# First and last tile reworked, and the norm's squares added in pairs on VectorE ahead of TensorE

## The chip, the cores and the metric

The kernel runs on all 8 cores of one Trainium2 chip. Each core computes one of the 8 sequences of the batch by itself, with its own copy of the weights' addresses; the cores exchange nothing. The metric is the device time of the slowest core in microseconds, over several runs.

## The reference

Two layers (DEPTH 2) over x of 2048 tokens by 1024 channels per sequence. What is computed in each:

```python
h = rmsnorm(x, norm_mix_gain[i])          # y = x * rsqrt(mean(x*x) + 1e-6) * gain
z = h @ w_in[i]                           # 1024 -> 3072, split in nine parts
y_a = rglru_group(...)                    # conv of width 4, two gates, linear recurrence over time
y_b = hgrn2_group(...)                    # gated recurrence with 64x64 states, in chunks of 64
y_c = shortconv_group(...)                # b * conv3(c * v)
x = x + concatenate([y_a, y_b, y_c]) @ w_out[i]
x = x + conv_ffn(rmsnorm(x, norm_ffn_gain[i]), ...)   # 1024 -> 2 x 2816, conv3, silu(g) * u, -> 1024
gate = sigmoid(x @ ple_w_gate[i])
x = x + gate * (p[i] @ ple_w_proj[i])
```

and at the very end `rmsnorm(x, final_norm_gain)`. So a token passes two norms of 1024 channels in each layer, and a final one.

## The kernel before

x lies transposed in SBUF for the whole run: 128 partitions by 8 blocks of channels by 2048 tokens, in fp32 (`x_res`). The work is cut in tiles of 512 tokens: four tiles of layer 0 and the same four of layer 1, numbered t = 0 to 7. The weights stream through 12 SBUF slots (`wbf`) in the order in which TensorE uses them; POOL issues a load as soon as TensorE has read what the slot held (`STREAM`, `w_read`). The first load waits for the sixth of the eight x blocks of tile 0. SP loads x, and it waits for `X1_AT` evictions of tile 0 (`s_ev`) before it issues the 2 MB load of tile 1. At the end SP writes each scaled block of 128 channels by 512 tokens with a DMA of its own.

Each engine is in order and follows an order written out by hand: `PE_SEQ`, `ACT_SEQ` and `DVE_SEQ` hold one letter per step, `unfold` turns each letter into (step, tile, number), and `PE_IN` and `ACT_IN` say in which order the 24 input projections I of a tile are computed and evicted. Between the orders only semaphores act.

The steps that matter here, for tile t:

- The mixer norm: `MS` squares the eight blocks of x on ScalarE into `hyM` in bf16, `MN` multiplies the eight blocks by a matrix of 1/1024 on TensorE and so sums over the channels, `MR` takes log and exp(-0.5 x) on ScalarE, `MH` scales x on VectorE into `hyM`.
- The FFN norm is the same with `FS`, `FN`, `FR` and `FH` in `hyF`. It follows the output projections `O`, whose results VectorE adds to x.
- `I` are input projections, `G` the RG gates, `S`, `T`, `N`, `P`, `X` and `H` the HGRN2 steps, `R` the sum of squares of the RG part. `KG` (kg, qgp, kd) are VectorE's products for the HGRN2 keys, `RE` the chunk recurrence, `RN` the RG scan.
- `U` is one pair of up projections (16 matmuls), followed by a convolution, SiLU and product; `D` are down projections.
- `PG` and `PP` are the gate and the ple projection of one output block. Before them `HP` copies x to bf16 on ScalarE (into `a_buf`, so only after all of `D`), then `PGS` takes the sigmoid and VectorE multiplies and adds.
- `ZS`, `ZN`, `ZR` and `ZX` are the final norm, as squares, sum, rsqrt and scaling, of tokens of layer 1.

While VectorE and ScalarE work on one tile's mixer, TensorE runs `D` of the tile before, and input projections of the tile run among the up projections of the tile before. `take` makes a TensorE group wait until its PSUM bank was read: the mixer has banks 0 to 2 (`accM`), the FFN 3 to 6 (`accF` and `po`).

## Time and profile before

| | us |
|---|---|
| median of 3 runs | 1676.51 |
| lowest, highest run | 1675.72, 1754.82 |
| the profiled execution | 1674.37 |
| its span on the slowest core | 1673.3 |
| TensorE busy | 1620.7 |
| VectorE busy | 1275.1 |
| ScalarE busy | 1095.8 |

The profile is of one execution. Its span runs from the first to the last instruction on the slowest core; the spans of the eight cores lie between 1670.3 and 1673.3 us. A busy TensorE counts from a matmul's start to its modelled end, so starts that follow one another show the pace better than the duration of one. Idle time stands ahead of the instruction that ends it, with what released it. The granted clock of TensorE (PEclk) is a share of 2.4 GHz; 0.50 is 1.2 GHz.

### The profile page before, as it was taken

Reading aid. Unit: us, or ns where it says so; the run is one execution under the profiler, and the core shown is the slowest. Engines: PE = TensorE matmul, PEld = TensorE weight load, DVE = VectorE, ACT = ScalarE, POOL = GpSimd, SP = SyncE. Lnnn points to the kernel's source line nnn. Section 1 sums busy time; section 2 is a strip of 40 time slices with the busy share of each in tenths; the row PEclk is TensorE's granted clock in tenths of the full one; section 3 lists DMA queues with packets and bytes.
Section 4 is the critical chain, followed back from the end, with each engine's and each line's share of the span. In section 5 each row is a group of like instructions: output and inputs, shape, how many; then the busy total and the mean of one; then the engine's idle time right before and its main releaser. Section 6 shows DMA issues by size and latency. Waiting matters only on the chain.

```text
span 1673.3 us, 29061 instructions; the slowest of 8 cores (1670.3 to 1673.3 us)
## 1 busy us (share of the span) xinstructions
PE 1620.7 (97%) x9008; PEld 758.1 (45%) x9008; DVE 1275.1 (76%) x2231; ACT 1095.8 (65%) x2064; POOL 505.9 (30%) x950
## 2 busy tenths in 40 slices
PE   6789999999999999999999999999999999999996
PEld 2344444444444454444444444444444444444442
DVE  4496788578985889767896688857897488978954
ACT  4857685667765686657856568666685576865634
POOL 3112333323332233323333233332333233333330
PEclk9889999999999999999999999999999999999999
DMA  9979999999999999999999999999999999999994
GB/s 161 181 129 138 153 119 179 163 161 153 120 140 167 144 144 123 148 163 152 134 127 154 151 155 128 128 162 153 152 125 137 160 152 148 138 186 162 164 177 99
DMA packets 146706, 248.08 MB, mean 148 GB/s; under 512 B 15872, under 2 KB 51328, under 8 KB 146560
## 3 DMA queue, kind: packets, MB, share of 16 engines
q0 software_dynamic: 137248, 229.04, 94.7%
q1 hardware_dynamic: 9312, 17.18, 3.8%
...
## 4 chain that ended last, share of the span: by engine, by line
PE 90%; DVE 3%; DMA 3%; ACT 2%; issue 1%; SPq 0%; DVEq 0%; ACTq 0%; POOLq 0%
PE ps_accF L405 42%; PE ps_accM L405 28%; PE ps_po L405 20%; DMA sb_x_res<-x 2%; DVE sb_fbuf L875 1%; DMA sb_wbf<-w 1%; ACT sb_fbuf L614 1%; DVE sb_hyM L875 0%; ACT sb_rA L614 0%; DVE sb_x_res L875 0%; ACT sb_a_buf L614 0%; DVE sb_rU L1040 0%; ACT sb_hyM L614 0%; ACT L610 0%; DVE sb_x_res L872 0%
## 5 line engine op out<-in xcount | busy, mean ns | idle before, releaser
L1134 POOL DMA_DIRECT2D sb_wbf<-w x928 | 494.7, 534 | 1123.0 <-PE ps_accF L405 516.5
L875 DVE SCALAR_TENSOR_TENSOR sb_fbuf<-sb_fbuf,sb_par 128x512 bf16<-128x512 bf16 x704 | 481.6, 746 | 61.3 <-ACT sb_fbuf L614 60.9
L405 PE MATMUL ps_accF<-sb_a_buf,sb_wbf 128*128 128x512 bf16 x1920 | 437.0, 379 | 4.8 <-DVE sb_x_res L872 1.6
L405 PE MATMUL ps_accF<-sb_hyF,sb_wbf 128*128 128x512 bf16 x1408 | 318.4, 379 | 0.2 <-ACT sb_fbuf L614 0.2
L405 PE MATMUL ps_po<-sb_hyF,sb_wbf 128*128 128x512 bf16 x1408 | 318.3, 379 | 0.0
L405 PE MATMUL ps_accM<-sb_hyM,sb_wbf 128*128 128x512 bf16 x1344 | 311.6, 380 | 6.4 <-DVE sb_hyM L875 3.7
L405 PEld LDWEIGHTS ps_accF<-sb_a_buf,sb_wbf 128*128 128x128 bf16 x1920 | 183.5, 98 | 227.3 <-issue 14.9
L405 PEld LDWEIGHTS ps_accF<-sb_hyF,sb_wbf 128*128 128x128 bf16 x1408 | 137.5, 98 | 166.1 <-issue 2.0
L405 PEld LDWEIGHTS ps_po<-sb_hyF,sb_wbf 128*128 128x128 bf16 x1408 | 137.4, 98 | 165.8 <-issue 1.3
L405 PEld LDWEIGHTS ps_accM<-sb_hyM,sb_wbf 128*128 128x128 bf16 x1344 | 130.6, 98 | 166.0 <-issue 14.0
L614 ACT ACTIVATE sb_fbuf<-sb_fbuf 128x512 bf16<-128x512 bf16 x176 | 109.9, 627 | 55.9 <-DVE sb_fbuf L875 54.8
L614 ACT ACTIVATE sb_fbuf<-ps_accF 128x512 bf16<-128x512 f32 x176 | 97.8, 593 | 58.7 <-PE ps_accF L405 58.1
L610 ACT ACT_TABLE_LOAD x97 | 124.5, 1283 | 2.7 <-PEq L209 1.1
L614 ACT ACTIVATE sb_fbuf<-ps_po 128x512 bf16<-128x512 f32 x176 | 97.5, 591 | 34.8 <-PE ps_po L405 34.6
L872 DVE TENSOR_TENSOR sb_a_buf<-sb_fbuf 128x512 bf16<-128x512 bf16 x176 | 72.3, 420 | 37.5 <-ACT sb_fbuf L614 33.4
L405 PE MATMUL ps_accM<-sb_kk,sb_wbf 128*128 128x512 bf16 x384 | 94.0, 379 | 1.2 <-DVE sb_kk L875 1.2
L872 DVE TENSOR_TENSOR sb_x_res<-sb_x_res,ps_accF 128x512 f32<-128x512 f32 x96 | 65.2, 680 | 25.6 <-PE ps_accF L405 24.5
L614 ACT ACTIVATE sb_fbuf<-ps_po,sb_par 128x512 bf16<-128x512 f32 x88 | 60.6, 689 | 32.0 <-DVE sb_a_buf L872 31.8
L614 ACT ACTIVATE sb_fbuf<-ps_accF,sb_par 128x512 bf16<-128x512 f32 x88 | 60.7, 690 | 30.8 <-DVE sb_a_buf L872 30.7
L879 DVE TENSOR_SCALAR sb_fbuf<-sb_fbuf,sb_par 128x512 bf16<-128x512 bf16 x176 | 61.9, 351 | 17.3 <-ACT sb_fbuf L614 11.2
L872 DVE TENSOR_TENSOR ps_accF<-sb_a_buf,ps_accF 128x512 f32<-128x512 bf16 x32 | 22.2, 694 | 67.9 <-PE ps_accF L405 67.8
L614 ACT ACTIVATE sb_hyF<-sb_x_res 128x512 bf16<-128x512 f32 x64 | 39.5, 628 | 47.6 <-DVE sb_x_res L872 47.2
...
## 6 DMA issues: line engine op xcount, KB each, us to landing
...
sb_wbf<-w POOLq DMA_DIRECT2D x128, 192.0 KB, 4.9
sb_wbf<-w POOLq DMA_DIRECT2D x128, 160.0 KB, 4.7
...
sb_x_res<-x SPq DMA_DIRECT2D x3, 2048.0 KB, 18.8
...
```

The costliest lines, as they stand in the source:

```text
L405: return e.matmul(out, lhsT, rhs, start=start, stop=stop, skip_group_check=skip)
L610: e.preload_act_table_set(name)
L614: return e.activation(out=out, in_=in_, func=func, **kw)
L872: return e.tensor_tensor(out=out, in0=in0, in1=in1, op=op)
L875: return e.scalar_tensor_tensor(out=out, in0=in0, scalar=scalar, in1=in1, op0=op0, op1=op1)
L879: return e.tensor_scalar(out=out, in0=in0, scalar1=s1, scalar2=None, op0=op0)
L1134: e.dma_start(out=wbf[sl][:, 0:n], in_=src).then_inc(s_wld[sl], 16)
```

## The change

The squares of a norm go to fp32, into four slots (`sqM`, `sqF`) that lie over the memory of `hyM` and `hyF`. VectorE adds them in pairs and rounds each sum to bf16 (`MA`, `FA`: four additions per norm), and TensorE sums four blocks instead of eight. Eight squares pass through four slots, so the squares of blocks 4 and 6 wait for the second and the third addition. This holds for the 8 mixer and the 8 FFN norms; the final norm keeps its eight bf16 squares.

In the first tile, the mixer takes its banks from five (0 to 4), the first three input projections are computed side by side, block by block of x, and `X1_AT` is 5. In the last tile, `HP` writes to `hyF` and waits for the up projections only; gate and ple projections, products, final norm and output are done for 256 tokens at a time (`PGL`, `PPL`, `PGSL`, `ZSL`, `ZNL`, `ZRL`, `ZXL`), each gate weight serving both halves. All three orders are written anew.

```diff
-X1_AT = 10
+X1_AT = 5
+HT = TT // 2
+Z_BANK = (7, 2)
+SQ_SLOT = (0, 1, 2, 3, 1, 2, 1, 2)
...
-        MBANK[_t, _name, _i] = len(MGI) % 3
+        MBANK[_t, _name, _i] = _n0 % 5 if _t == 0 else (len(MGI) - _n0) % 3
...
         def MN(t, s):
             pst = take(MBANK[t, "MN", 0], s_mrs, 2 * t + 1)
-            for k in range(KC):
-                e.wait_ge(s_msq, 8 * t + k + 1)
-                i_ = mm(pst[:], onesD[:], hyM[:, k, :], k == 0, k == KC - 1)
+            for a in range(4):
+                e.wait_ge(s_mad, 4 * t + a + 1)
+                i_ = mm(pst[:], onesD[:], sumM[a], a == 0, a == 3)
             i_.then_inc(s_mg, 1)
...
+        def first_three():
+            ns = in_first(3)
+            pst = {}
+            for k in range(KC):
+                e.wait_ge(s_hyM, k + 1)
+                for a, n in enumerate(ns):
+                    if k == 0:
+                        pst[a] = take(MBANK[0, "I", n], s_ev, ev(0, n))
+                    w = weights(0, G_IN(n)) if k == 0 else wbf[QI[0, G_IN(n)] % NW]
+                    wv = w[:, 0:1024].rearrange("p (k n) -> p k n", k=8)
+                    i_ = mm(pst[a][:], wv[:, k, :], hyM[:, k, :], k == 0, k == KC - 1)
...
+        def PGL(t, i):
+            n, cols = i % KC, slice(HT * (i // KC), HT * (i // KC) + HT)
+            w = weights(t, G_PG(n)) if i < KC else wbf[QI[t, G_PG(n)] % NW]
...
         def MS(t, k):
...
-            i_ = act(hyM[:, k, :], x_res[:, k, tile_slice(t)], AF.Square)
+            if k in (4, 6):
+                e.wait_ge(s_mad, 4 * t + k // 2)
+            i_ = act(sqM[:, SQ_SLOT[k], :], x_res[:, k, tile_slice(t)], AF.Square)
...
         def HP(t, k):
-            e.wait_ge(s_fg, FGI[t, "D", KC - 1])
-            act(a_buf[:, 8 + k, :], x_res[:, k, tile_slice(t)], AF.Copy)._wait_ge(
+            e.wait_ge(s_fg, FGI[t, "D", KC - 1] if t < NTL - 1 else FGI[t, "U", 43])
+            act(a_buf[:, 8 + k, :] if t < NTL - 1 else hyF[:, k, :], x_res[:, k, tile_slice(t)], AF.Copy)._wait_ge(
...
+        def MA(t, a):
+            if a == 0 and t > 0:
+                e.wait_ge(s_mg, MGI[t - 1, "MN", 0])
+            if a > 0:
+                e.wait_ge(s_mad, 4 * t + a)
+            tt(sumM[a], sqM[:, SQ_SLOT[2 * a], :], sqM[:, SQ_SLOT[2 * a + 1], :], ALU.add)._wait_ge(
+                s_msq, 8 * t + 2 * a + 2).then_inc(s_mad, 1)
...
+        for i in range(2 * KC):
+            k, at = i % KC, TT * (NT - 1) + HT * (i // KC)
+            e.wait_ge(s_zx, 8 * (NT - 1) + i + 1)
+            e.dma_start(out=out_d[128 * k:128 * k + 128, at:at + HT], in_=x_res[:, k, at:at + HT]).then_inc(s_out, 16)
```

How the orders move, at three places. The first is VectorE around the mixer norm of tile 1, while tile 0 is in its mixer; `sb_kg`, `sb_qgp`, `sb_Sbf<-sb_kg` and `sb_eGl` are one step `KG`, and the additions are `sb_sum<-sb_hyM` and `sb_hyM<-sb_hyM`. Before:

```order
L981 SCALAR_TENSOR_TENSOR sb_kg<-sb_kk,sb_fbuf 128x512
L875 SCALAR_TENSOR_TENSOR sb_qgp<-sb_qgp,sb_hyF 128x512
L872 TENSOR_TENSOR sb_Sbf<-sb_kg,sb_hyF 128x512
L987 COPY sb_eGl<-sb_hyF 128x8
L872 TENSOR_TENSOR sb_Pm<-ps_accM,sb_cbf 128x512 x2
L875 SCALAR_TENSOR_TENSOR sb_hyM<-sb_x_res,sb_par,sb_rsM 128x512 x6
L872 TENSOR_TENSOR sb_Pm<-ps_accM,sb_cbf 128x512 x2
L875 SCALAR_TENSOR_TENSOR sb_cb<-sb_uM,sb_par,sb_rC 128x512 x2
L875 SCALAR_TENSOR_TENSOR sb_hyM<-sb_x_res,sb_par,sb_rsM 128x512
```

and now:

```order
L959 TENSOR_TENSOR sb_Pm<-ps_accM,sb_cbf 128x512 x2
L959 TENSOR_TENSOR sb_sum<-sb_hyM 128x512
L959 TENSOR_TENSOR sb_hyM<-sb_hyM 128x512 x2
L1082 SCALAR_TENSOR_TENSOR sb_kg<-sb_kk,sb_fbuf 128x512
L962 SCALAR_TENSOR_TENSOR sb_qgp<-sb_qgp,sb_hyF 128x512
L959 TENSOR_TENSOR sb_Sbf<-sb_kg,sb_hyF 128x512
L1088 COPY sb_eGl<-sb_hyF 128x8
L959 TENSOR_TENSOR sb_hyM<-sb_hyM 128x512
L1082 SCALAR_TENSOR_TENSOR sb_kg<-sb_kk,sb_fbuf 128x512
```

The additions stand ahead of and between the last two KG steps, which before were done first; the scaling (`sb_hyM<-sb_x_res`) follows them, four in a row and then one, where before six and then one stood ahead of the recurrence.

The second is ScalarE at the same place (`sb_hyM<-sb_x_res` are the squares, `sb_vtok` the last two evictions of tile 0). Before:

```order
L614 ACTIVATE sb_hyF<-sb_fbuf 128x512
L614 ACTIVATE sb_fbuf<-sb_fbuf,sb_der 128x512
L614 ACTIVATE sb_hyM<-sb_x_res 128x512 x5
L614 ACTIVATE sb_vtok<-ps_accM 128x4x128
L614 ACTIVATE sb_hyM<-sb_x_res 128x512 x3
L614 ACTIVATE sb_vtok<-ps_accM 128x4x128
L614 ACTIVATE sb_rsM<-ps_accM,sb_eps_t 128x512
```

and now:

```order
L676 ACTIVATE sb_fbuf<-sb_fbuf,sb_der 128x512
L676 ACTIVATE sb_hyM<-sb_x_res 128x512 x4
L676 ACTIVATE sb_cb<-sb_uM 128x512
L676 ACTIVATE sb_ccv<-sb_ccv 128x2x2
L676 ACTIVATE sb_vtok<-ps_accM 128x4x128
L676 ACTIVATE sb_hyM<-sb_x_res 128x512 x2
L676 ACTIVATE sb_vtok<-ps_accF 128x4x128
L676 ACTIVATE sb_hyM<-sb_x_res 128x512 x2
L676 ACTIVATE sb_rsM<-ps_accM,sb_eps_t 128x512
```

The squares now stand in groups of four, two and two, with an addition of VectorE to be waited for at the fifth and the seventh, and the same evictions between them.

The third is the end of TensorE's order (`sb_a_buf,sb_wbf` or `sb_hyF,sb_wbf` the gate, `sb_kk` the ple projection, `sb_onesD` the final norm). Before:

```order
L405 MATMUL ps_accF<-sb_kk 128x512 x4
L405 MATMUL ps_po<-sb_kk 128x512 x2
L405 MATMUL ps_accF<-sb_a_buf,sb_wbf 128x512 x16
L405 MATMUL ps_po<-sb_kk 128x512 x2
L405 MATMUL ps_po<-sb_hyM,sb_onesD 128x512 x8
```

and now:

```order
L419 MATMUL ps_accF<-sb_hyF,sb_wbf 128x256 x8
L419 MATMUL ps_po<-sb_kk 128x256 x2
L419 MATMUL ps_accF<-sb_hyF,sb_wbf 128x256 x8
L419 MATMUL ps_po<-sb_kk 128x256 x4
L419 MATMUL ps_po<-sb_hyM,sb_onesD 128x256 x8
L419 MATMUL ps_po<-sb_kk 128x256 x2
L419 MATMUL ps_accM<-sb_hyM,sb_onesD 128x256 x8
```

All groups are half as wide, and the sum of the first half stands between the last two ple projections.

## Rows read from the trace of the kernel before

**Rows 1.** Page, parts 1 and 2: busy us and share, instructions; busy tenths in 40 slices.

```profile
PE 1620.7 (97%) x9008; PEld 758.1 (45%) x9008; DVE 1275.1 (76%) x2231; ACT 1095.8 (65%) x2064; POOL 505.9 (30%) x950
...
PE   6789999999999999999999999999999999999996
```

**Rows 2.** PE timeline: start, us, engine, line, operands, count, idle before and releaser.

```profile
126.84 1.89 PE L405 MATMUL ps_po<-sb_hyF,sb_onesD 128*128 128x512 bf16 x8
...
128.57 1.89 PE L405 MATMUL ps_accM<-sb_hyM,sb_wbf 128*128 128x512 bf16 x8
```

**Rows 3.** PE timeline of the first 120 us.

```profile
18.33 4.03 PE L405 MATMUL ps_accM<-sb_hyM,sb_wbf 128*128 128x512 bf16 x8 [3.66 <-DVE sb_hyM L875]
...
62.76 3.74 PE L405 MATMUL ps_accM<-sb_wbf,sb_hyM 128*128 128x128 bf16 x64
...
72.74 2.66 PE L405 MATMUL ps_accM<-sb_hyM,sb_onesD 128*128 128x512 bf16 x5 [6.25 <-ACT sb_hyM L614]
...
112.60 0.59 PE L405 MATMUL ps_accM<-sb_cb,sb_wbf 128*128 128x512 bf16 x2
```

**Rows 4.** ACT timeline around the squares of tile 1.

```profile
71.97 2.71 ACT L614 ACTIVATE sb_hyM<-sb_x_res 128x512 bf16<-128x512 f32 x5 [4.44 <-DMA sb_x_res<-x]
```

**Rows 5.** DVE timeline around the scaling of tile 1.

```profile
79.22 4.05 DVE L875 SCALAR_TENSOR_TENSOR sb_hyM<-sb_x_res,sb_par,sb_rsM 128x512 bf16<-128x512 f32 x6
```

**Rows 6.** DMA issues in 44 to 56 us: count, KB each, median us to landing.

```profile
sb_x_res<-x SPq DMA_DIRECT2D x1, 2048.0 KB, 26.1
```

**Rows 7.** DVE lines by form: count, busy us, mean ns of one, idle before.

```profile
L872 DVE TENSOR_TENSOR sb_uM<-sb_uM,sb_cb 128x512 f32<-128x512 f32 x16 | 11.1, 692 | 17.5 <-ACT sb_cb L614 17.1
...
L875 DVE SCALAR_TENSOR_TENSOR sb_x_res<-sb_x_res,sb_par,sb_rsM 128x512 f32<-128x512 f32 x32 | 22.2, 744 | 3.4 <-ACT sb_rsM L614 3.4
...
L875 DVE SCALAR_TENSOR_TENSOR sb_fbuf<-sb_fbuf,sb_eGl,ps_accM 128x64 f32<-128x64 f32 x168 | 37.8, 274 | 2.0
```

**Rows 8.** Windows, sum of seven stretches, down projection to recurrences, one per tile.

```profile
sum 235.00, PE 233.28 PEld 113.87 DVE 219.30 ACT 140.92 POOL 77.08; mean PE 33.33 PEld 16.27 DVE 31.33 ACT 20.13 POOL 11.01
```

**Rows 9.** The two weight loads that POOL issued at 13.2 and 13.8 us.

```profile
DMA to landing us min/median/max: 6.5/7.5/8.4
```

**Rows 10.** Weight loads issued from 22.8 to 30.6 us.

```profile
L1134 POOL DMA_DIRECT2D sb_wbf<-w x5: 528/531/536, 22.9 to 30.5; - x5
...
DMA to landing us min/median/max: 15.2/15.6/16.6
```

**Rows 11.** The eleven weight loads issued from 30.5 to 50.8 us.

```profile
DMA to landing us min/median/max: 14.7/15.4/19.2
```

**Rows 12.** Windows: stretch, length, busy us of each engine, PEclk, DMA share, GB/s.

```profile
72.00:80.00 8.00, 6.30 (x28) 2.22 (x28) 1.99 (x4) 7.69 (x17) 0.00 (x0) 0.50 1.09 179
```

**Rows 13.** ACT lines by form, columns as for DVE.

```profile
L614 ACT ACTIVATE sb_rsM<-ps_po,sb_eps_t 128x512 f32<-128x512 f32 x4 | 2.7, 682 | 0.6 <-PE ps_po L405 0.6
...
L614 ACT ACTIVATE sb_fcar<-sb_fbuf 128x4 bf16<-128x4 bf16 x176 | 36.6, 208 | 0.0
```

**Rows 14.** PE timeline of the last gate projections.

```profile
1637.26 5.75 PE L405 MATMUL ps_accF<-sb_a_buf,sb_wbf 128*128 128x512 bf16 x16 [0.87 <-DVE sb_x_res L872]
...
1654.19 3.61 PE L405 MATMUL ps_accF<-sb_a_buf,sb_wbf 128*128 128x512 bf16 x16 [0.23 <-DVE sb_x_res L872]
```

**Rows 15.** ACT timeline, the table load after the last square.

```profile
1660.63 1.28 ACT L610 ACT_TABLE_LOAD   x1
```

**Rows 16.** DVE timeline, the last scalings.

```profile
1663.38 5.39 DVE L875 SCALAR_TENSOR_TENSOR sb_x_res<-sb_x_res,sb_par,sb_rsM 128x512 f32<-128x512 f32 x8 [3.43 <-ACT sb_rsM L614]
```

**Rows 17.** The output issues of SP from 1663 us on.

```profile
L1163 SPq DMA_DIRECT2D out<-sb_x_res x8: 332/360/757, 1664.2 to 1668.9; - x8
...
DMA to landing us min/median/max: 2.7/3.3/4.4
```

**Rows 18.** The last weight load, issued by POOL at 1631.40 us.

```profile
DMA to landing us min/median/max: 16.9/16.9/16.9
```

**Rows 19.** Waits of PE from 140 to 1440 us: total us, times, longest.

```profile
PE ps_accM L405 <- DVE sb_Sbf L1026: 0.2, 1, 0.2
```

More of the change, by code:

```diff
@@ L107, in unfold @@
     for c in "".join(seq.split()):
-        kind, per = kinds[c]
+        kind, per, *first = kinds[c]
         q = seen[c] = seen.get(c, -1) + 1
-        out.append((kind, q // per, q % per))
+        out.append((kind, q // per + sum(first), q % per))
     return out
 PE_IN = """
-ambcuswvxjlkdfehgtiqprno
-mabcuwvxstjldkferhigqpno
-abcmuwvxtsjhkdleigfqpnor
-cbauvwxstjlmdkeghfqpiron
-abcmvuwxstjlkehdgifqropn
-abcvuwxtsmjlkefdgrpqhnoi
-bacuwvsmxtjkldfeiphgronq
-acuvbmwxjtslkdefqhgrionp
+abcskvujlwmtrfexdqigphno
+muabwxcvstjldkehrfoiqpgn
+buacvwmxsthkjedlifnqogrp
+acbuwvxstmjldekqigfnporh
+bamcvuwxtslekjdnhirqfgpo
+avbcuwxmtsjlkefgqdphroin
+abcuwmvsxjtklfedhpironqg
+uavbmwcxsjtldkfeqhirgpon
 """.split()
 ACT_IN = """
-ambucsvjlkdefhgtiqprno
-mabcuvstjkldefrhigpqno
-abcmuvstjhkldefigqpnor
-bcauvstjmldkehgqfpinro
-abcmvustjlkehdigfqrnpo
-abcvutsmjlkedgfprhqnio
-bacuvmstjkledfiphrgnoq
-acuvbmjtslkdfeqhrignpo
+bacsukvljmtredfqgphion
+muabcvstdjlkefrhoiqpng
+buacvmsthkjeldifnoqgpr
+abcuvstmjlkdeqgifpnhro
+bamcvutslekjdhnrqifgpo
+avbucmstjlkefqgdphrnoi
+abcumvsjtkldfehpirogqn
+uavbmcsjtldkefqrhigpno
 """.split()
@@ L198, in weights_of @@
         return [G_DN(n, 2 * hf), G_DN(n, 2 * hf + 1)]
-    if kind == "PG":
+    if kind == "PG" or kind == "PGL" and s < KC:
         return [G_PG(s)]
@@ L313, in _build @@
     s_mrs = sem("m_rstd")
+    s_mad = sem("m_pair_sum")
+    s_fad = sem("f_pair_sum")
     s_hyM = sem("m_normed")
@@ L385, in ev, with in_first @@
         return EVI[t, n]
-    def in_first(t):
-        return ord(PE_IN[t][0]) - ord("a")
+    def in_first(count):
+        return [ord(c) - ord("a") for c in PE_IN[0][:count]]
     def in_last(t):
@@ L1159, in sp_program @@
                         in_=x_d[:, TT * i:TT * i + TT].rearrange("(k p) t -> p k t", p=128)).then_inc(s_xin[i], 16)
-        for i in range(NT):
+        for i in range(NT - 1):
             for k in range(KC):
```

165 lines of the change are left out of this document (121 added, 44 removed), and 4 rows, old and new, of tables (ACT_KINDS, DVE_KINDS).

## The prediction

> **What bounds the kernel now.** I read the page first. TensorE is busy 1620.7 of 1673.3 us, and 9 tenths or more in every slice but the first three and the last: between the ends the matmuls themselves are the time, and only the ends hold idle TensorE time [rows 1]. What a matmul costs in that middle is seen from two starts: the eight matmuls of a norm begin at 126.84 and the next group at 128.57, so eight take 1.73 us, 0.216 us each [rows 2].
>
> The start is next. TensorE begins the first projection at 18.33, ends tile 0's projections at about 66.5 (62.76 + 3.74) and then waits 6.25 us for the squares of tile 1 [rows 3]. ScalarE says why: it stood idle 4.44 us for the load of x and squared from 71.97 [rows 4]. That 2 MB load took 26.1 us [rows 6], so it was issued at about 45.8. VectorE then scales tile 1 from 79.22 [rows 5], and the output projection of tile 0 begins at 112.60 [rows 3].
>
> The end: TensorE leaves the gate and ple projections at about 1658 (1654.19 + 3.61 [rows 14]), then come a table load at 1660.63, log, exp, eight scalings of 0.67 us from 1663.38 (5.39 us), and the last output lands 4.4 us after its issue at 1668.9 [rows 14 to 17]. The profiled execution took 1674.37 us, 1.1 over its span; the median of the three runs is 2.1 us above that, so I add 2.1 to a sum made on the profile.
>
> **The change, part by part.** *Norms.* Every mixer norm and FFN norm issues 4 matmuls for 8. Of 16 such norms the mixer norms of tiles 0 and 1 lie where TensorE idles anyway; the other 14 lie in the full middle: 14 x 4 x 0.216 = 12.1 us less. Both ends: 16 x 4 x 0.216 = 13.8 if all count, 0 if another engine takes their place.
>
> The price is 64 additions on VectorE. None of this form is in the trace. An fp32 product of two 128x512 tiles takes 0.692 us [rows 7], which is nearest; bounds are the 0.27 of a 64-column step, which is mostly fixed cost, and the 0.744 of a scaling. So 64 x 0.69 = 44 us, on an engine busy 1275 us in all. In the seven stretches from the down projection to the recurrences, where VectorE is fullest, it works 219.3 of 235 us, which leaves 2.2 us in each [rows 8]. The new order puts three additions at most of each tile in such a stretch (the FFN ones, among the O additions) and the mixer's ones ahead of it, among the FFN steps. Three cost 2.1 us: just covered. I take 0, with an upper bound of 8 us. The squares now write fp32. An fp32 output of this size takes 0.68 us with a bias operand [rows 13] and the bf16 squares are 0.54 apart [rows 4]: at worst 0.14 x 128 = 18 us on an engine busy 1096 of 1673; I take 0.
>
> *First tile.* The squares of blocks 4 and 6 reuse slots that VectorE must have summed. Squares 6 and 7 now follow the third addition (0.7 later), and the fourth stands ahead of the last matmul (0.7), less what was hidden: the first scaling is 1.2 us later, 17.4. The interleaved start needs three weights instead of one. The third lands at 13.8 + 8.4 = 22.2 [rows 9]. Then 21 of 24 matmuls remain, 4.5 us, so three groups are done at 26.8 to 27.0. Before, they were done at 26.3. So the interleaving gains nothing here: 0.7 us lost, as the weights and not the scalings come last.
>
> The x load now follows the fifth eviction instead of the tenth. In the new order that is the seventh group on TensorE, at about 34: 11.5 us earlier, landing at about 60. But it takes its bandwidth from the weights. Eleven weights issued from 30.5 to 50.8 land between 45.7 and 70.0, 2.4 us apart, while x loads [rows 10, 11]; the five issued from 22.9 to 30.5 land from 39.5 to 45.7, 1.55 us apart [rows 10], and TensorE wants one per 1.73. Moved up, the slow stretch falls inside the projections of tile 0: weights 13 to 20 land from 41 to 60, the 24th at about 66, and TensorE ends them at about 69 instead of 66.5. ScalarE, in order, evicts the last SILU groups at 66 to 67, loads a table (1.3), does two exps and can square from about 69.7 instead of 71.97. Of these 2.2 us the longer chain takes all: the additions that squares 4 and 6 wait for, and, in the order, three VectorE steps of kg (2.0 us) between the third addition and the fourth. The scaling of tile 1 starts at about 79.3, as before. Behind it VectorE does two scalings fewer ahead of the recurrence, so the RG norm comes 1 us sooner, but four projections follow it instead of three: O0 starts at about 113.2, 0.6 later. Last, in tile 0 only 7.33 us of matmuls (four I and a G) stand between the FFN norm and U0, where 11.2 stood, and they must hide a table load (1.28), log and exp behind the gate sigmoids, and 8 scalings of 0.67. From the end of O7 I count 7.5 us to the first scaling and 12.9 to the last, where U0's eighth matmul could run at 11.9: U0 stalls about 1 us. Sum for the start: 1.6 us lost. Bounds: 6 us gained (the whole 6.25 wait goes), 6 lost.
>
> *Last tile.* The gate projection reads its copy of x as each block is ready and not after all of D. That would take 2.3 us off the slow first 16 matmuls (5.75 us for 3.45 [rows 14]), but half-width groups ask for a gate weight every 1.1 us, and the eighth is issued at 1631.40 and lands 16.9 us later, 1648.3 [rows 18]. So the eighth half group ends at 1649.2, then 8 gate groups of 0.88 and 7 ple groups of 0.22 follow: 1657.8, the time at which the last gate group ends today. A 256-column matmul isn't in the trace; between 0.108 (half) and 0.216 I take 0.11.
>
> From that point, T, today 15.5 us pass to the end. Afterwards: ple 13 and 14, the norm of the first half and ple 15, 1.5; table load, log and exp of the first half end at T+2.6. For half widths I interpolate: ScalarE 0.68 at 512 and 0.21 at 4 columns give 0.44; VectorE 0.744 at 512 and 0.274 at 64 give 0.48, 0.40 apart [rows 7, 13]. Five squares, one matmul, log and exp: T+5.5. Eight scalings of 0.40: T+8.8. SP needs 0.36 us [rows 17] and a wait for each of 16 issues, some 0.45 apart from T+3.1: the last at T+9.8, so SP and not VectorE paces the output. Landing, as today 3.3 to 4.4 [rows 17]: T+13.1 to 14.2. Gain 1.3 to 2.4, I take 1.8 (bounds -2 and 5). The Trainium skill, "DMA: Bandwidth & Descriptors", section "Anatomy of one DMA", has about 2.0 us fixed and bytes/436e3 us on top; by it a 128 KB transfer lands 0.3 us sooner than a 256 KB one and splitting buys little. The rows say 3.3 us for the median of 256 KB, and by them the sum stands.
>
> **Sum:** 12.1 - 1.6 + 1.8 = 12.3 us. 1674.4 - 12.3 = 1662.1 profiled, 1664.2 as a median.
>
> **Rivals.** *The early x load does pay (0.17).* If the weights suffer less than 2.4 us each, squares start by 66, the wait of 6.25 goes, and with a tail at its better bound the ends give 6 + 4: 1676.5 - 22 = 1654. For it: ScalarE and VectorE are both idle before 72. Against: the weights' spacing.
>
> *The clock falls in the first tile (0.07).* The granted clock is at 0.50, 1.2 GHz, from 72 to 80 us, after TensorE had gone idle at 66.5 [rows 12]. If gaps between late weights bring it down by weight 17, eight groups take 3.4 instead of 1.7 to 2.4 us: about 10 us lost, total gain 2: 1674. The Trainium skill, "DMA: Bandwidth & Descriptors", section "Issuing engines are not separate DMA queues", says that DMAs of all issuing engines share the same 16 DMA engines and interleave; by that the load must slow the weights, and the trace agrees (1.55 against 2.4 us).
>
> *The norms were no bound (0.06).* Where the chain O, square, sum, rsqrt, scaling was just covered, 4 matmuls less are 4 less of cover, the change gives no time, only the tail: 1675. Against: TensorE has no wait over 0.2 us from 140 to 1440 [rows 19].
>
> *VectorE becomes the bound, slower (0.06).* VectorE works in order; if the additions delay the O additions that free the three banks, or the recurrences, each is paid in full. Place: from the down projection to O7 of each tile. It decides once more than the 2.2 us spare in a stretch is asked for. Price: all 64 at 0.61 apart are 39 us, less 12.1: 1676.5 + 27 = 1703; half of them, 1684.
>
> **Numbers.** Forecast 0.64, the four rivals 0.36. Range 1655 to 1674: it holds the forecast with the bounds of start, tail and hidden additions, and the near parts of the rivals; left out are the slower case and half the better one. 2% is 33.5 us, about what a measurement of this kernel can tell from no change; all gains together (13.8 + 6 + 5) stay under it. Even VectorE's full price is 1.6%. Faster by over 2%: 0.03; within: 0.95; slower: 0.02.
>
> **What would show it.** Norm groups of four matmuls with no gap before the next: 12 us right. TensorE's first projection near 18.3 with three groups done near 27; x issued near 34 and landed near 60; gaps among the projections at 51 to 66; the scaling of tile 1 near 79. At the end, gate groups waiting for weights until 1648 minus what came before; a last issue by SP after VectorE's last scaling. Wrong, if waits of TensorE on VectorE appear between 140 and 1440, if the start moves by more than 4 us, or if the clock is at half before tile 0's projections end.

## The result and the profile after

The changed kernel takes 1661.14 us (median of 4 runs, 1660.87 to 1662.70), the kernel before 1676.12 beside it: a ratio of 0.9918 with a 95% interval of 0.9906 to 0.9931, so 13.7 us less (11.6 to 15.8). By the 2% bound that is no change. The forecast of 1664.2 was 3 us too high and the range held the time. The profiled execution took 1662.70 us, with a span of 1661.7 on core 4, for 1674.37 and 1673.3 before. In some executions of any of these kernels the cores of a die, or pairs of them, show a lower granted clock and take over 20 us longer, so the experiments are compared by dies that show none of it as well as by whole runs.

The page of the changed kernel, parts 1 and 2 (columns as in [rows 1]):

```profile
PE 1605.6 (97%) x9032; PEld 761.1 (46%) x9032; DVE 1317.2 (79%) x2319; ACT 1113.7 (67%) x2094; POOL 504.3 (30%) x950
...
PE   5879999999999999999999999999999999989996
```

TensorE is 15.1 us less busy, VectorE 42.1 us busier (64 additions at 0.688, less than that where they overlap) and ScalarE 17.9, of which 15.4 are 12 more table loads, 109 of 1.28 us for 97. Neither engine made TensorE wait in the middle for more than 0.8 us in all. TensorE's waits from 140 to 1430 us (in total, times, longest):

```profile
PE ps_accM L419 <- ACT sb_rC L676: 0.3, 1, 0.3
PE ps_accF L419 <- DVE sb_hyF L962: 0.3, 1, 0.3
PE ps_accM L419 <- ACT sb_au L676: 0.2, 1, 0.2
```

A norm in the middle, in TensorE's timeline (columns as in [rows 2]), with the group that follows it:

```profile
317.55 0.38 PE L419 MATMUL ps_po<-sb_kdT,sb_onesD 128*128 128x512 bf16 x1
317.76 0.81 PE L419 MATMUL ps_po<-sb_hyF,sb_onesD 128*128 128x512 bf16 x3
318.41 1.89 PE L419 MATMUL ps_accF<-sb_a_buf,sb_wbf 128*128 128x512 bf16 x8
```

Four matmuls, 0.86 us from start to start and no gap, where eight took 1.73 [rows 2]. This was the first step of the prediction.

The start, TensorE again:

```profile
18.03 0.59 PE L419 MATMUL ps_accM<-sb_hyM,sb_wbf 128*128 128x512 bf16 x1 [2.56 <-DVE sb_hyM L962]
19.03 0.59 PE L419 MATMUL ps_accM<-sb_hyM,sb_wbf 128*128 128x512 bf16 x1 [0.41 <-DMA sb_wbf<-w]
21.67 0.58 PE L419 MATMUL ps_accF<-sb_hyM,sb_wbf 128*128 128x512 bf16 x1 [2.05 <-DMA sb_wbf<-w]
...
63.05 1.95 PE L419 MATMUL ps_accF<-sb_wbf,sb_hyM 128*128 128x128 bf16 x32 [0.42 <-ACT sb_sgg L676]
...
70.99 0.38 PE L419 MATMUL ps_accM<-sb_sum,sb_onesD 128*128 128x512 bf16 x1 [1.68 <-ACT sb_vtok L676]
...
72.64 0.59 PE L419 MATMUL ps_accM<-sb_hyM,sb_onesD 128*128 128x512 bf16 x1 [1.07 <-DVE sb_hyM L959]
...
75.13 0.58 PE L419 MATMUL ps_accM<-sb_hyM,sb_onesD 128*128 128x512 bf16 x1 [1.90 <-DVE sb_hyM L959]
...
112.90 0.59 PE L419 MATMUL ps_accM<-sb_cb,sb_wbf 128*128 128x512 bf16 x2 [1.03 <-ACT sb_uM L676]
...
139.62 0.38 PE L419 MATMUL ps_accF<-sb_hyF,sb_wbf 128*128 128x512 bf16 x1 [0.28 <-DVE sb_hyF L962]
140.28 2.21 PE L419 MATMUL ps_accF<-sb_hyF,sb_wbf 128*128 128x512 bf16 x9 [0.29 <-DVE sb_hyF L962]
```

The interleaved groups wait for their third weight, as foreseen. The wait of 6.25 us before the sum of tile 1 [rows 3] has become one of 1.68, 1.07 and 1.90, and yet O0 begins at 112.90 where it began at 112.60. ScalarE and VectorE show what stands in between (same columns, ScalarE's line first):

```profile
67.47 2.17 ACT L676 ACTIVATE sb_hyM<-sb_x_res 128x512 f32<-128x512 f32 x4
```

```profile
71.81 0.69 DVE L959 TENSOR_TENSOR sb_hyM<-sb_hyM 128x512 bf16<-128x512 f32 x1 [1.44 <-ACT sb_hyM L676]
72.42 0.68 DVE L1082 SCALAR_TENSOR_TENSOR sb_kg<-sb_kk,sb_fbuf 128x512 bf16<-128x512 f32 x1
...
74.30 0.69 DVE L959 TENSOR_TENSOR sb_hyM<-sb_hyM 128x512 bf16<-128x512 f32 x1
...
77.21 2.74 DVE L962 SCALAR_TENSOR_TENSOR sb_hyM<-sb_x_res,sb_par,sb_rsM 128x512 bf16<-128x512 f32 x4 [0.34 <-ACT sb_rsM L676]
```

The squares start 4.5 us sooner than in [rows 4], with no wait for x; the scaling only 2.0 us sooner than in [rows 5]: additions and the steps of kg take the rest.

The last tile holds something that the prediction did not name. TensorE's waits from 1430 us to the end, in total, times, longest:

```profile
PE ps_accF L419 <- DMA sb_a_buf<-w: 4.2, 1, 4.2
PE ps_accF L419 <- DMA sb_wbf<-w: 2.8, 7, 0.8
PE ps_accF L419 <- ACT sb_a_buf L676: 1.7, 4, 0.6
```

The first ple group of tile 6 is the one that waits. It stands behind all eight O groups and two gate groups, as in the kernel before, and TensorE reaches it at 1487.5, 18.1 us after the start of O0, where it took 18.9. But its weights come only at 1491.7. GpSimd's timeline, and behind it the same place in the kernel before:

```profile
1467.73 0.53 POOL L1252 DMA_DIRECT2D sb_wbf<-w  x1 [0.55 <-PE ps_accF L419]
1472.60 0.70 POOL L1260 DMA_DIRECT2D sb_a_buf<-p  x1 [4.35 <-issue]
1473.30 0.56 POOL L1262 DMA_DIRECT2D sb_a_buf<-w  x1
1473.85 2.65 POOL L1252 DMA_DIRECT2D sb_wbf<-w  x5
```

```profile
1482.76 0.70 POOL L1142 DMA_DIRECT2D sb_a_buf<-p  x1 [2.51 <-PE ps_accF L405]
1483.45 0.56 POOL L1144 DMA_DIRECT2D sb_a_buf<-w  x1
1484.01 0.55 POOL L1134 DMA_DIRECT2D sb_wbf<-w  x1
1486.59 1.06 POOL L1134 DMA_DIRECT2D sb_wbf<-w  x2 [2.03 <-issue]
```

The program has GpSimd wait there for the end of the down projection. Before, it issued the load 0.7 us after that end (O0 begins at 1482.04), here 3.2 us after it (O0 begins at 1469.39). So some 2.5 of the 4.35 us are a wait for nothing that the profile shows ("issue"). Such a standing of GpSimd, 2.0 to 3.7 us long elsewhere, comes about every 200 us in both kernels; before, it fell behind the ple load and here ahead of it. Its cause is open. The rest of the lateness is a landing of 18.2 us after issue for 16.7 before, and the 0.8 us by which TensorE came sooner.

The wait costs more than its own length. The stretch from O0 to the first up projection of tile 7 in the changed kernel and in the kernel before, and the microseconds right behind the wait (columns as in [rows 12]):

```profile
1469.39:1508.67 39.28, 34.26 (x149) 14.59 (x148) 24.63 (x38) 19.24 (x30) 10.78 (x20) 0.96 1.09 168
1491.70:1493.70 2.00, 1.97 (x6) 0.76 (x7) 1.30 (x3) 0.00 (x0) 0.00 (x0) 0.66 1.14 176
1493.70:1497.00 3.30, 3.30 (x12) 1.32 (x11) 2.13 (x4) 2.60 (x3) 0.00 (x0) 0.69 1.07 167
```

```profile
1482.04:1517.48 35.44, 33.83 (x154) 14.51 (x152) 24.13 (x37) 20.00 (x31) 10.78 (x20) 1.00 1.10 185
```

TensorE had done nothing for 4.2 us, and then its granted clock lay at 0.50, 1.2 GHz, from about 1492.5 to 1495.5 us; six of the eight cores show such a fall in this stretch. The stretch takes 3.8 us longer although its norm is 0.86 shorter: 4.7 us lost on the slowest core, of which 3.5 are waits and some 1.2 slower matmuls. Over the eight cores it takes 34.3 to 39.4 us (median 36.9) for 35.0 to 35.7 (35.5) before, so the median core loses 2.3. The two cores with the longest stretch, 4 and 5, are also the two with the longest spans.

The tail, in the timelines of ScalarE and SP, and the page's line on the last outputs (count, KB each, median us to landing):

```profile
1648.66 1.28 ACT L672 ACT_TABLE_LOAD   x1
```

```profile
1651.56 8.46 SPq L1286 DMA_DIRECT2D out<-sb_x_res  x16
```

```profile
out<-sb_x_res SPq DMA_DIRECT2D x16, 128.0 KB, 2.0
```

From the end of the down projection (1627.2 for 1636.4) to the end of the span it is 34.5 us for 36.9: 2.4 less; in the medians of the eight cores 33.4 for 36.6. But from the last table load to the end it is 13.0 us here against 12.7 in the profiled core before [rows 15], and over eight cores 12.4 to 13.1 against 11.6 to 12.7: the part behind the load won nothing. The load only stands closer to the down projection.

### The profile page after: what moved, and what is told of

Same layout as the page of the kernel before. It is cut to its first block, busy times and chain, and to the rows that moved or that the text cites. A ratio compares the mean times of both kernels' runs of the same rounds, so it can differ in the third digit from the quotient of the medians.

```text
span 1661.7 us, 29299 instructions; the slowest of 8 cores (1657.6 to 1661.7 us)
## 1 busy us (share of the span) xinstructions
PE 1605.6 (97%) x9032; PEld 761.1 (46%) x9032; DVE 1317.2 (79%) x2319; ACT 1113.7 (67%) x2094; POOL 504.3 (30%) x950
## 4 chain that ended last, share of the span: by engine, by line
PE 90%; DMA 4%; ACT 3%; DVE 2%; issue 1%; SPq 0%; POOL 0%; DVEq 0%; ACTq 0%; POOLq 0%
PE ps_accF L419 43%; PE ps_accM L419 26%; PE ps_po L419 21%; DMA sb_wbf<-w 2%; DMA sb_a_buf<-w 1%; ACT L672 1%; DMA sb_x_res<-x 0%; ACT sb_hyF L676 0%; DVE sb_rU L962 0%; DVE sb_x_res L962 0%; DVE sb_hyF L962 0%; ACT sb_rA L676 0%; ACT sb_hyM L676 0%; ACT sb_rI L676 0%; ACT sb_gg L676 0%
## 5 line engine op out<-in xcount | busy, mean ns | idle before, releaser
L419 PE MATMUL ps_accF<-sb_a_buf,sb_wbf 128*128 128x512 bf16 x1856 | 420.9, 379 | 2.1 <-DMA sb_wbf<-w 2.0
L419 PE MATMUL ps_accF<-sb_hyF,sb_wbf 128*128 128x512 bf16 (+1 forms) x1536 | 335.3, 370 | 3.3 <-ACT sb_a_buf L676 1.4
L419 PE MATMUL ps_accM<-sb_hyM,sb_wbf 128*128 128x512 bf16 x1280 | 299.2, 382 | 4.7 <-DVE sb_hyM L962 2.6
L419 PEld LDWEIGHTS ps_accF<-sb_a_buf,sb_wbf 128*128 128x128 bf16 x1856 | 177.6, 98 | 215.6 <-issue 11.2
L419 PEld LDWEIGHTS ps_accF<-sb_hyF,sb_wbf 128*128 128x128 bf16 x1536 | 149.4, 98 | 173.4 <-issue 8.6
L419 PEld LDWEIGHTS ps_accM<-sb_hyM,sb_wbf 128*128 128x128 bf16 x1280 | 124.5, 98 | 155.9 <-issue 12.7
L676 ACT ACTIVATE sb_hyF<-sb_x_res 128x512 f32<-128x512 f32 (+1 forms) x72 | 44.1, 627 | 78.4 <-DVE sb_x_res L959 61.6
L419 PE MATMUL ps_accM<-sb_kk,sb_wbf 128*128 128x512 bf16 x360 | 87.5, 379 | 0.0
L676 ACT ACTIVATE sb_fbuf<-ps_accF,sb_par 128x512 bf16<-128x512 f32 x88 | 60.6, 689 | 33.6 <-DVE sb_a_buf L959 33.4
L676 ACT ACTIVATE sb_hyM<-sb_x_res 128x512 f32<-128x512 f32 (+2 forms) x104 | 57.7, 590 | 19.5 <-PE ps_accM L419 8.6
## 6 DMA issues: line engine op xcount, KB each, us to landing
out<-sb_x_res SPq DMA_DIRECT2D x24, 256.0 KB, 10.2
sb_a_buf<-w POOLq DMA_DIRECT2D x7, 512.0 KB, 12.8
```

Source lines behind the costliest of these rows:

```text
L419: return e.matmul(out, lhsT, rhs, start=start, stop=stop, skip_group_check=skip)
L676: return e.activation(out=out, in_=in_, func=func, **kw)
```

## The experiments

Beside the ratio of whole runs each run has a second figure: the median span of the four cores of a die, over those dies whose cores all show a granted clock of 0.986 or more, less the same of the kernel before on that chip, with a 95% interval. For the changed kernel it is -13.2 us (1658.7 against 1671.9, the latter from one execution). Runs 1 to 4, 5 to 8, 9 to 11 and 12 were made on four chips, each beside the kernel before but none beside the changed kernel. So a difference from the changed kernel is one between two chips, and one of about 1 us is no proven difference.

| run | edit | ratio (95%) | us against before, by dies |
|---|---|---|---|
| 1 | x load after the tenth eviction | 0.9923 (0.9910 to 0.9936) | -12.8 (-14.5 to -12.0) |
| 2 | first three groups plain | not used | -13.2 (-14.2 to -12.5) |
| 3 | each sum matmul twice | 0.9985 (0.9972 to 0.9998) | -2.4 (-4.3 to -1.3) |
| 4 | each addition twice | not used | +10.2 (9.5 to 11.3) |
| 5 | full-width tail | none | -11.6 (-12.8 to -10.8) |
| 6 | before, x load early | none | -3.2 (-4.5 to -2.6) |
| 7 | norms of tiles 0, 1 whole | none | -14.0 (-15.2 to -13.0) |
| 8 | first ple group later | none | -10.0 (-12.2 to -7.8) |
| 9 | output from two queues | 0.9916 (0.9904 to 0.9929) | -12.6 (-14.1 to -11.6) |
| 10 | edits 1 and 7 | 0.9910 (0.9897 to 0.9923) | -13.4 (-14.3 to -13.0) |
| 11 | edit 8, ple load further back | 0.9912 (0.9897 to 0.9928) | -13.2 (-14.4 to -12.4) |
| 12 | edits 7 and 9, early table | 0.9908 (0.9886 to 0.9929) | -14.9 (-16.4 to -12.0) |

**Run 3, the middle.**

```diff
             for a in range(4):
                 e.wait_ge(s_mad, 4 * t + a + 1)
-                i_ = mm(pst[:], onesD[:], sumM[a], a == 0, a == 3)
+                mm(pst[:], onesD[:], sumM[a], a == 0, False)
+                i_ = mm(pst[:], onesD[:], sumM[a], False, a == 3)
```

(and the same in FN)

> The changed kernel with every matmul of a mixer or FFN norm issued twice, so that TensorE works eight matmuls per norm as in the kernel before, while the squares and the additions stay as changed (the sum in the bank is doubled, which is wrong by a factor and right in time). Theory A (TensorE's time is the middle's time): 14 norms in the full stretch cost 14 x 4 x 0.216 = 12.1 us, all 16 at most 13.8: a ratio of 0.999 to 1.000, the gain gone. Theory B (the norms are no bound, the gain comes from the ends): 0 to 2 us more, 0.992 to 0.993.

Measured: 10.8 us more by dies, 11.2 by the ratios. Theory A holds: with TensorE's matmuls back and all else as changed, four fifths of the gain are gone. Over 56 matmuls in 14 norms that is 0.19 to 0.20 us each, a little under the 0.216, and the ratio of 0.9985 is just under the 0.999 expected.

**Run 4, the price on VectorE.**

```diff
+            tt(sumM[a], sqM[:, SQ_SLOT[2 * a], :], sqM[:, SQ_SLOT[2 * a + 1], :], ALU.add)._wait_ge(
+                s_msq, 8 * t + 2 * a + 2).then_inc(s_mad_first, 1)
             tt(sumM[a], sqM[:, SQ_SLOT[2 * a], :], sqM[:, SQ_SLOT[2 * a + 1], :], ALU.add)._wait_ge(
-                s_msq, 8 * t + 2 * a + 2).then_inc(s_mad, 1)
+                s_mad_first, 4 * t + a + 1).then_inc(s_mad, 1)
```

(and the same in FA)

> The changed kernel with each of the 64 additions on VectorE done twice, the second waiting for the first: some 0.7 us x 64 = 45 us more on VectorE, now busy 1317 of 1662 us. Theory A (the additions are hidden): 0 to 4 us more, a ratio of 0.992 to 0.994. Theory B (VectorE has little left where the additions stand, so that the change pays for some of them and further ones cost in full): 15 to 45 us more, 1.001 to 1.019. In between, the price per addition tells how much of them the change itself already pays.

Measured: 23.4 us more than the changed kernel by dies. So 64 more additions, 43 us of VectorE, cost 0.37 us apiece: in between the theories. TensorE on core 5 from 140 to 1450 us, the changed kernel's core 5 from 140 to 1430 behind it, and the largest group of waits in the first stretch:

```profile
140.00:1450.00 1310.00, 1295.69 (x7224) 608.60 (x7223) 1087.62 (x1885) 892.72 (x1687) 411.10 (x771) 1.00 0.96 145
```

```profile
140.00:1430.00 1290.00, 1288.67 (x7219) 608.47 (x7219) 1055.75 (x1838) 894.96 (x1691) 410.90 (x772) 1.00 1.02 147
```

```profile
PE ps_accF L421 <- DVE sb_a_buf L961: 9.0, 7, 2.7
```

Nearly the same number of matmuls takes 20 us longer, at an unchanged clock, and TensorE idles 14.3 us for 1.3. Of this 9.0 us are paid once a tile, seven times, where the down projection waits for the last gate products, ahead of which the next tile's mixer additions stand on VectorE; the rest lies in shorter waits and in a wider spacing of the matmuls. In the first two tiles the median core begins O0 1.4 us later than in the changed kernel and the first up projection 3.3 us later (on core 5 it is 5.6 and 7.6). That VectorE can turn the change into a loss was right as a mechanism: 64 additions cost no such waits and 128 do. The doubled addition also makes each norm's own chain of squares and sums longer, and the run does not tell that from VectorE being full.

**Runs 1, 6, 7 and 10, the start.**

```diff
-X1_AT = 5
+X1_AT = 10
```

Run 6 is the reverse of it, in the kernel before. Run 7:

```diff
-            for a in range(4):
-                e.wait_ge(s_mad, 4 * t + a + 1)
+            for k in range(KC if t < 2 else 0):
+                e.wait_ge(s_msq, 8 * t + k + 1)
+                i_ = mm(pst[:], onesD[:], hyM[:, k, :], k == 0, k == KC - 1)
+            for a in range(4 if t >= 2 else 0):
+                e.wait_ge(s_mad, 4 * (t - 2) + a + 1)
...
-            i_ = act(sqM[:, SQ_SLOT[k], :], x_res[:, k, tile_slice(t)], AF.Square)
+            i_ = act(sqM[:, SQ_SLOT[k], :] if t >= 2 else hyM[:, k, :], x_res[:, k, tile_slice(t)], AF.Square)
...
```

(and `MA` makes no additions for tiles 0 and 1)

> The changed kernel with the load of x for tile 1 put back behind the tenth eviction. Theory A (the early load is worth little, because the sum, the steps of kg and the recurrence of tile 1 stand behind it): the load is issued about 10 us later (near 46 us) and lands near 72, the squares of tile 1 start near 72 instead of 67.5, the first scaling of tile 1 comes near 81 to 82 instead of 77.2, and the output projection of tile 0 starts 1 to 4 us later than 112.9: a ratio to the kernel before of 0.993 to 0.994. Theory B (the early load carries the change): 8 us or more come back, 0.997 or above. Theory C (the start is bounded by the weights alone): no difference, 0.992.

> The kernel before with one edit alone: the load of x for tile 1 after the fifth eviction and not after the tenth. Theory A (the load is not what the start waits for once the projections and what follows them are counted): 0 to 1.5 us less, a ratio of 0.999 to 1.000; TensorE's wait of 6.25 us before the first squares' matmul gets shorter, but what stands between the last projection and the output projection of tile 0 stays about 46 us. Theory B (the wait of 6.25 us is the load's and is paid in full): 4 to 6 us less, 0.9965 to 0.9975.

> The changed kernel with the mixer norms of tiles 0 and 1 as they were: eight bf16 squares, eight matmuls, no additions; the other fourteen norms stay changed. TensorE idles in both places. Theory A (the additions lie on the path there: a chain of squares, additions and steps of kg stands before the first scaling): the first scaling is 0.8 us earlier, that of tile 1 about 2 us, and 1 to 3 us less in all, a ratio of 0.990 to 0.9912. Theory B (weights and recurrences set both places): no difference, 0.992.

> The changed kernel with both edits at once: the mixer norms of tiles 0 and 1 in eight bf16 squares and eight matmuls, and the load of x for tile 1 behind the tenth eviction. Alone the first edit gave 0.5 to 1 us, the second cost about 1 us, and in the kernel before the early load alone was worth 3 to 4 us. Theory A (the additions before the first scaling of tile 1 took what the early load brings, so that without them it is worth 3 to 4 us again): this run is 3 to 4 us slower than the one with the norms whole and x early, some 2 us slower than the changed kernel. Theory B (the load's worth hangs on the order of the groups, not on the additions): about 1 us slower than the one with the norms whole, level with the changed kernel.

Medians over the undisturbed cores of each profiled execution, us:

| kernel | x issued | x lands | projections end | squares | O0 | projections' end to O0 |
|---|---|---|---|---|---|---|
| before | 45.6 | 71.2 | 66.2 | 71.3 | 111.5 | 45.1 |
| before, x early (6) | 31.0 | 54.5 | 66.6 | 67.5 | 108.0 | 41.6 |
| changed | 35.7 | 59.8 | 67.0 | 67.5 | 113.1 | 46.0 |
| x late (1) | 42.4 | 66.6 | 66.7 | 67.2 | 112.8 | 46.1 |
| norms whole (7) | 36.2 | 60.0 | 67.5 | 68.0 | 111.1 | 43.9 |

In the kernel before, the load of x held up the squares, and its early issue alone gives 3.2 us: less than theory B and more than theory A of run 6, a miss of both. It costs the projections 0.4 us. In the changed kernel the squares stand behind the projections, a table load and two exps, not behind x. Even behind the tenth eviction, which the new order brings 3 us forward, x lands just in time, so run 1 is within 0.4 us of the changed kernel by dies (0.8 by the ratios): theory C, or the lowest edge of A; B falls. A's times did not come: 46 for the issue, 72 for landing and squares, 81 to 82 for the scaling (77.0 measured). Run 6's TensorE, core 5, against the changed kernel's: no additions stand between, and O0 comes 4.0 us earlier than in [rows 3].

```profile
68.60 2.45 PE L405 MATMUL ps_accM<-sb_hyM,sb_onesD 128*128 128x512 bf16 x5 [1.70 <-ACT sb_hyM L614]
...
108.64 0.59 PE L405 MATMUL ps_accM<-sb_cb,sb_wbf 128*128 128x512 bf16 x2
```

Run 7 says how much of this is the additions. Its TensorE, core 5:

```profile
69.93 3.31 PE L419 MATMUL ps_accM<-sb_hyM,sb_onesD 128*128 128x512 bf16 x8 [1.68 <-ACT sb_vtok L679]
...
109.95 0.59 PE L419 MATMUL ps_accM<-sb_cb,sb_wbf 128*128 128x512 bf16 x2 [0.88 <-ACT sb_uM L679]
```

Eight matmuls run through in 3.3 us where the four waited for additions from 70.99 to 75.7. From the projections' end to O0 it is 2.1 us less than in the changed kernel and 2.3 more than in run 6. So the additions take about half of the 4.4 us lost there against run 6; the other half goes with the new order, by elimination and not by a run of its own. In the time run 7 gives 0.8 us, just under theory A's 1 to 3 and no proven difference. In run 10, on another chip, the late x costs it 0.6, with intervals that overlap, and O0 stands at 111.1 in both: theory B of run 10, the load's worth hangs on the order.

**Run 2, the interleaved start.**

```diff
-            if t == 0 and n in in_first(3):
-                if n == in_first(1)[0]:
-                    first_three()
-                return
```

> The changed kernel with the first three projections one after the other again, each waiting only for its own weight. Theory A: the weights land at about 17.3, 18.9 and 21.5 us and the eight scalings end near 22, so the three groups end near 26 instead of 27.6, and what follows is held up by later weights: 0 to 1.5 us less in all, a ratio of 0.991 to 0.992. Theory B (the interleaving is what saves the start): 1 to 3 us more, 0.993 to 0.994.

Measured: -13.2 by dies, the same as the changed kernel. In its trace the three groups end near 28 us and not near 26: the first seven matmuls come 0.66 us apart, at the pace of VectorE's scalings, and the next nine 0.35. Neither gain nor loss from the interleaving: A's lower edge in the time, but not by the way that A named.

**Run 5, the tail.** PE_SEQ, ACT_SEQ and DVE_SEQ end as before, SP issues eight full outputs, and:

```diff
-                i_ = mm(pst[:], wv[:, k, :], a_buf[:, 8 + k, :], k == 0, k == KC - 1)
+                i_ = mm(pst[:], wv[:, k, :], a_buf[:, 8 + k, :] if t < NTL - 1 else hyF[:, k, :], k == 0, k == KC - 1)
```

> The changed kernel with its tail at full width again: eight gate groups, eight ple groups, one norm and eight outputs of 512 columns; the gate projection still reads the copies of x as each is ready. Theory A (the two halves are worth what the prediction gave the tail): from the end of the down projection to the end 36 to 37 us, as in the kernel before (36.9), against 34.5 in the changed kernel, a ratio of 0.993. Theory B (the early copies made the gain and the halves none): about 34.5, ratio 0.992, no difference that can be measured.

The expectation was put on the time from the end of the down projection to the end: 36 to 37 us by theory A, about 34.5 by B. Measured, over the undisturbed cores of each profiled execution: 33.2 to 34.1 (median 33.8), for 32.7 to 35.1 (33.4) in the changed kernel and 35.8 to 37.7 (36.6) before. That is theory B: the early copies of x make the gain of the tail, and the halves add nothing that shows. TensorE on core 5, for the 5.75 us of [rows 14]:

```profile
1627.41 3.61 PE L419 MATMUL ps_accF<-sb_hyF,sb_wbf 128*128 128x512 bf16 x16 [0.81 <-DVE sb_x_res L959]
...
1642.20 3.61 PE L419 MATMUL ps_accF<-sb_hyF,sb_wbf 128*128 128x512 bf16 x16 [0.23 <-DVE sb_x_res L959]
```

With full groups and early copies 19.1 us pass from the end of the down projection to the end of the last gate group and 15.1 from there to the end; in the changed kernel's core 4 it is 20.9 and 13.6, before 21.2 and 15.7. The halves win 1.5 us behind the last gate group and lose 1.8 ahead of it. From the table load to the end run 5 takes 11.7 to 12.2 us. By dies the whole run is 1.6 us longer than the changed kernel; this difference does not lie in the tail, and ahead of it the two kernels are the same.

**Run 9, SP's pace.**

```diff
+            if i >= KC and i % 2 == 1:
+                continue
             e.wait_ge(s_zx, 8 * (NT - 1) + i + 1)
```

with the odd blocks issued in the same way at the end of ScalarE's program.

> The changed kernel with the odd blocks of the second half of the output issued by ScalarE's queue, which is idle then, and the even ones by SP as before. In the changed kernel SP issues 16 in 8.5 us, some 0.53 apart, and ends about 2 us after VectorE's last scaling. Theory A (SP's pace ends the kernel): the last issue comes right behind the last scaling and the end 1.5 to 2 us sooner, a ratio of 0.9907 to 0.9910 or, core by core, some 1.7 us less than the changed kernel. Theory B (the landing of what was issued sets the end, whoever issues it): 0 to 0.5 us less.

Measured: no difference in the time (0.9916 against 0.9918). In the timelines of core 4, ScalarE's queue and SP's:

```profile
1655.53 2.74 ACTq L948 DMA_DIRECT2D out<-sb_x_res  x4
```

```profile
1651.98 6.61 SPq L1292 DMA_DIRECT2D out<-sb_x_res  x12
```

The last issue ends at 1658.6, 9.5 us behind the table load at 1649.1, against 11.4 before the edit (1660.0 and 1648.7), and the span ends at 1661.1, 12.0 behind it against 13.0. Of 1.9 us won in the issues 1.0 reaches the end, and 0.8 in the medians of eight cores (12.7 and 12.0): the last block lands later behind its issue, with medians of 2.3 and 2.7 us on the two queues for 2.0. A's mechanism, half its size, between the two theories; the time of whole runs does not show it.

**Runs 8 and 11, the new wait in the last tile.**

```diff
-DhrDDOOOOOOOOggpfppgpgggggppppUUU
+DhrDDOOOOOOOOggfggpppgpgggppppUUU
```

and in run 11 also:

```diff
-            if g == (G_PG(PLE_AT) if t < NTL - 1 else G_UP(PLE_LAST, 0)):
+            if g == (G_PG(3 if t == NTL - 2 else PLE_AT) if t < NTL - 1 else G_UP(PLE_LAST, 0)):
```

> The changed kernel with one edit in TensorE's order in the last tile: the FFN norm's matmuls and two gate groups ahead of the first ple group of tile 6 instead of behind it. In the changed kernel that ple group waits 4.2 us at 1487.5 for a load issued at 1472.6. Theory A (the wait is paid in full): 3.5 to 4.2 us less, a ratio of 0.9893 to 0.9900. Theory B (what comes behind is set by weights that land late, or by the FFN norm's chain, and takes the time back): 0 to 1.5 us less.

> The changed kernel with TensorE's order of the last tile as in the run with ple later (the FFN norm and two gate groups ahead of the first ple group of tile 6), and the ple load of tile 6 two weights further back in GpSimd's stream. In the changed kernel GpSimd stands 4.35 us at 1468.3 for the end of the down projection ahead of that load, with gate weights behind it. Theory A (that standing is what made the ple group, or in the other order the gate groups, late): the waits of TensorE from 1480 to 1500, some 4 to 5 us in both orders, fall below 1.5 and the time by 2.5 to 4 us against the changed kernel. Theory B (the outputs and the weights share the transfers, and the weights are late by that alone): the waits move again and the time stays within 1 us of the changed kernel or above it, as with ple later.

Measured: run 8 is 3 us slower than the changed kernel by dies, run 11 level with it. TensorE's waits in run 8 from 1440 to 1610 us, core 5:

```profile
PE ps_accF L419 <- DMA sb_wbf<-w: 2.6, 1, 2.6
PE ps_accF L419 <- DVE sb_x_res L959: 1.9, 2, 1.7
```

and in run 11, core 4:

```profile
PE ps_accF L419 <- DMA sb_a_buf<-w: 3.8, 1, 3.8
PE ps_accF L419 <- DVE sb_x_res L959: 1.4, 2, 0.9
```

In run 8 the wait moved from the ple weights to a gate weight; in run 11, on five of the eight cores, it went back to the ple weights. Both orders add one on VectorE. So theory A falls as a forecast of the time in both runs, and of run 8 it missed by over 6 us. But run 11 did not take away what it was meant to. GpSimd on core 5:

```profile
1473.78 1.05 POOL L1252 DMA_DIRECT2D sb_wbf<-w  x2 [3.25 <-issue]
1474.82 0.72 POOL L1260 DMA_DIRECT2D sb_a_buf<-p  x1
```

It stands behind the same weight as before the edit, now ahead of a plain weight load and 2.1 us beyond the end of the down projection (1471.67). So whether that standing makes the loads late was not tested, and what the transfers' sharing adds is not separated. Run 8's profiled execution lies at 1660.0 by its undisturbed die, among its fastest, and does not show where its 3 us go. What order would hide the loads stays open.

**Run 12, together.** Edits 7 and 9, and in HP, ahead of the first copy of the last tile:

```diff
+            if t == NTL - 1 and k == 0:
+                table(SIGMOID)
```

> The changed kernel with three edits that the runs so far point to: the mixer norms of tiles 0 and 1 whole (from the end of tile 0's projections to the first matmul behind the norm of tile 1 12.2 us for 13.6), the odd outputs of the last half on ScalarE's queue (the span behind the last table load some 0.5 us shorter), and the sigmoid table of the last tile loaded ahead of the copies of x, not behind them (the first sigmoid waited 1.3 us for it). Theory A (each is on the path and they add up): 1.4 + 0.5 + 0.5 to 1.0, so 2.4 to 2.9 us less than the changed kernel, a ratio of 0.990. Theory B (the gate groups go by the landing of their weights, so what is won ahead of them is waited away): 0.5 to 1.5 us less, 0.991.

Measured: 0.9908, not told apart from the changed kernel's 0.9918. By dies -14.9, with an interval that holds the changed kernel too. The figure hangs on the bound of 0.986 for the clock here: with 0.98 it would be -16.5 (-18.6 to -13.1). It is the lowest of all and no proven gain, and decides between neither theory. Its profiled execution took 5972 us, so no trace shows its parts.

## Why the prediction held, point by point

*The norms, 12.1 us:* right in mechanism and nearly in size; run 3 gives 10.8 to 11.2 for the matmuls alone.

*Additions and fp32 squares, 0:* right in the middle (0.8 us of waits from 140 to 1430). The price of one was well bounded: 0.688 us, 0.69 taken. The fp32 squares are (2.17 - 0.62) / 3 = 0.52 apart, so the 0.14 kept as a bound isn't there. In tile 1 the additions are not hidden, as the prediction said, and take about 2 us up to O0 (run 7).

*First tile:* first scaling 17.03 (17.4 forecast), third weight 21.53 (22.2), three groups done 27.6 (26.8 to 27.0), x issued 35.7 (34) and landed 59.6 (60). **The step that missed is the weights' landing under the early load.** Put at 2.4 us each for weights 13 to 20, they ran from 38.6 to 55.6 us at (55.6 - 38.6) / 7 = 2.4, just so, but two to four us ahead of the forecast (whose 41 to 60 are 2.7 apart and not 2.4), so that the 24th landed at 63.7 and not 66, and the projections ended at 66.9, not 69. With it the squares came at 67.5 instead of 69.7 and the scaling at 77.2 instead of 79.3. Yet O0 came at 112.9 (113.2 forecast): the 2 us were lost again behind the scaling, in the order of the recurrence, which the prediction had taken for a gain of 1. Two errors cancelled. Over the eight cores O0 is 1.5 us later than before, not 0.6. The stall in U0 is 0.57 us, not 1.0.

*Between O0 and the first U group* the kernel takes 24.97 us for 28.42. Of the 3.45, 1.73 is one group moved behind, 0.86 the norm, 0.48 two waits of the kernel before; 0.4 is not assigned. The prediction counted no gain there beside the norm.

*Last tile:* the prediction put nothing for the wait of 4.2 us for ple weights nor for the fall of the clock behind it. From O0 to the first up projection they cost 4.7 us on the slowest core and 2.3 on the median one. The down projection's end is at 1627.2; the prediction's sum would have it at 1636.4 - 12.1 + 1.6 = 1625.9.

*Tail, 1.8 us:* 2.4 in the profiled cores, 3.2 in the medians of the eight. The steps came nearly as forecast. The prediction's times for the gate stand on the timeline of the kernel before, 9.2 us later at the down projection's end. On it the eighth half group ends at 1639.7 + 9.2 = 1648.9 (1649.2 forecast) and the last gate group at 1657.4 (1657.8). From there 13.5 us pass to the end (13.1 to 14.2 forecast, 15.5 before). Inside that two sizes cancel: SP issues (8.46 - 0.33) / 15 = 0.54 apart, not 0.45, so that the last issue stands at T+11.5 and not T+9.8, and it lands in 2.0 us, not 3.3 or more. What the prediction did not see is that the halves are not what pays: run 5 has the same tail without them. It had named the 2.3 us of the early copies and struck them out because half-width groups must wait for weights. In the changed kernel the first eight half groups wait 0.8 us for weights and 1.8 us for ScalarE's copies and sigmoids: a price of the halves, though only in part by the weights.

**The sum on the profiled cores:** O0 +0.3; O0 to the first U group -3.45 + 1.73 = -1.7; from there to the down projection's end, one group more, -6.1 - 1.7 = -7.8; tail -2.4. Together -11.6, the difference of the two spans. In the -7.8 are 13 norms of 0.86, -11.2; the ple stretch, +4.7; the stall in U0, +0.6. The 1.9 left over is gain; 0.7 of it are waits of the kernel before at the last down projections ahead of O0, and 1.2 is not assigned. So the total came out right by luck as well: losses that were not forecast stand against small waits of the kernel before that were not counted, and the tail's gain against the wrong cause.

*Rivals:* the early load that pays fell for the changed kernel (run 1), though half of its 6 us lay in the kernel before (run 6). That the norms are no bound fell with run 3. VectorE as the bound did not come about at 64 additions and did in part at 128 (run 4). The clock did not fall in the first tile: 1.00 up to 72 us, 0.52 from 72 to 80 and 0.50 from 80 to 88, behind the projections as before [rows 12].
